# Weight tiles held behind the second x block, modulations spread between tiles, and forget rows handed to attention in two parts

### What does this kernel compute?

```python
h = modulate(rmsnorm(x, g_ffn1), sh1, sc1)
x = x + 0.5 * gt1[:, None, :] * swiglu(h, w_ffn1_in, w_ffn1_out)
h = modulate(rmsnorm(x, g_mix), sh2, sc2)
z = h @ w_in                                     # (B,T,IN_COLS)
q, k, v = heads(z[..., :OFF_K]), heads(z[..., OFF_K:OFF_V]), heads(z[..., OFF_V:OFF_F])
logf = log_sigmoid(z[..., OFF_F:OFF_B] + b_f)    # one forget value per head and frame
# attention: F = cumsum(logf over past and new frames)
s = einsum('bhqd,bhkd->bhqk', qb, k_all) * scale + (Fq[..., :, None] - F[..., None, :])
p = softmax(where(k_pos <= q_pos, s, -inf))
o = einsum('bhqk,bhkd->bhqd', p, v_all)
# gated short convolution, merge, w_out, and a second FFN follow
```

### Which lines change?

Opening: the ring issues only its first three tiles ahead of x block 1; the others are issued once block 1 has landed (GpSimd waits for it), and the loads of x blocks 2 to 4 are placed behind. In the loop of block 0 all squares of block 1 come at j=2, its sum at j=2, its modulations at j=4, 5 and 6.

Handover: each token block has its own buffers for the log values and for the split rows, in place of two taken in turn. The row loads of the first head pair come in two parts: columns 0 to 511 right behind block 0's store, the others behind block 4's. Scores of query and key block 0 wait for the first part alone.

```diff
-        FLFS = [fx(4096, 512), RX[0:16, 13312 // 4:13312 // 4 + 512]]
-        FHS = [...]
+        FLFA = rg16(2176, NT)
+        FHA = RG[0:16, 6528:6528 + 3 * NT].rearrange("p (r t) -> p r t", r=3)
...
-        ring.pump()
-        load_x(1, waits=[ada_early[(0, 3)][1].w])
-        x2_tok = load_x(2, waits=[ring.get(("w1i", 4))[1].w])
-        x3_tok = load_x(3, waits=[x2_tok])
-        load_x(4, waits=[x3_tok])
+        ring.pump(3)
+        x1_tok = load_x(1, waits=[ada_early[(0, 3)][1].w])
...
         P.dma("gpsimd", lambda e: e.dma_start(out=WF[:], in_=w_f), writes=[B_wf])
+        P.wait_only("gpsimd", [x1_tok])
+        ring.pump()
+        x2_tok = load_x(2, waits=[ring.get(("w1i", 4))[1].w])
+        x3_tok = load_x(3, waits=[x2_tok])
+        load_x(4, waits=[x3_tok])
...
-        PRE = [[[], [], many("sq", 0, 4), many("sq", 4, 8), [], many("mod", 0, 2), many("mod", 2, 5), many("mod", 5, 8)],
+        PRE = [[[], [], many("sq", 0, 8), [], many("mod", 0, 2), many("mod", 2, 5), many("mod", 5, 8), []],
...
-                if tb < 4 and j == (4, 1)[tb > 0]:
+                if tb < 4 and j == (2, 1)[tb > 0]:
                     n_stats(tb + 1)
...
-            FLF, B_flf = FLFS[tb % 2], B_flfs[tb % 2]
-            FH, B_fh = FHS[tb % 2], B_fhs[tb % 2]
+            FLF, B_flf = FLFA[:, t0:t0 + n], B_flfa[tb]
+            FH, B_fh = FHA[:, :, t0:t0 + n], B_fhs[tb]
...
             def sums():
-                if tb == 4:
-                    last_sums()
-                    row_loads(0)
-                    return
                 last_sums()
+                if tb == 0:
+                    row_loads(0, 0)
+                if tb == 4:
+                    row_loads(0, 1)
...
-        def row_loads(c):
+        def row_loads(c, part=None):
             st = c % 2
             q_ = "gpsimd" if c == 0 else "sync"
-            P.dma(q_, lambda e: e.dma_start(out=q_aug[st][64:65, :, :], in_=fd[0:1, 2 * c:2 * c + 2, :]),
-                  reads=B_fd + [B_qone[st]], writes=[B_qrow[st]])
...
+            lo, hi, bl, wr = {None: (0, NT, B_fd, (0, 1)), 0: (0, 512, B_fd[0:1], (0,)),
+                              1: (512, NT, B_fd[1:], (1,))}[part]
+            P.dma(q_, lambda e: e.dma_start(out=q_aug[st][64:65, :, lo:hi], in_=fd[0:1, 2 * c:2 * c + 2, lo:hi]),
+                  reads=bl + [B_qone[st]], writes=[B_qrow[st][i] for i in wr])
...
-                    mm(items, [B_k[st_][hh][i // 4], B_krow[st_], B_kone[st_], B_q[st_][hh][qb], B_qrow[st_],
-                               B_qone[st_], B_const], [PBB[b]])
+                    mm(items, [B_k[st_][hh][i // 4], B_krow[st_][i > 3], B_kone[st_], B_q[st_][hh][qb],
+                               B_qrow[st_][qb > 0], B_qone[st_], B_const], [PBB[b]])
```

More of the change, by code:

```diff
@@ L339, in build_program @@
         FR = fx(6144, 512)
-        FT1S = [fx(0, 512), RG[0:16, 1536:2560].bitcast(F32)]
-        FT2S = [fx(2048, 512), RG[0:16, 2560:3584].bitcast(F32)]
-        FLFS = [fx(4096, 512), RX[0:16, 13312 // 4:13312 // 4 + 512]]
+        rg16 = lambda off, n: RG[0:16, off:off + 2 * n].bitcast(F32)
+        FT1S = [fx(0, 512), rg16(14208, 512)]
+        FT2S = [fx(2048, 512), rg16(15232, 512)]
         FFB = [fx(8192, 512), fx(10240, 512)]
-        FHS = [RX[0:16, (2 * CH + 12288) // 4:(2 * CH + 12288) // 4 + 768].bitcast(BF16).rearrange(
-            "p (r t) -> p r t", r=3), RG[0:16, 0:1536].rearrange("p (r t) -> p r t", r=3)]
+        FLFA = rg16(2176, NT)
+        FHA = RG[0:16, 6528:6528 + 3 * NT].rearrange("p (r t) -> p r t", r=3)
         mv = RG[:, 0:8 * NT].rearrange("p (k t) -> p k t", k=8)
@@ L852, in build_program @@
         B_q = [[[Buf() for _ in range(5)] for _ in range(2)] for _ in range(2)]
-        B_qrow = [Buf() for _ in range(2)]
+        B_qrow = [[Buf(), Buf()] for _ in range(2)]
         B_k = [[[Buf() for _ in range(5)] for _ in range(2)] for _ in range(2)]
-        B_krow = [Buf() for _ in range(2)]
+        B_krow = [[Buf(), Buf()] for _ in range(2)]
         B_v = [[Buf() for _ in range(5)] for _ in range(2)]
@@ L863, in build_program @@
         B_ft1s, B_ft2s, B_fr = [Buf(), Buf()], [Buf(), Buf()], Buf()
-        B_fhs = [Buf(), Buf()]
-        B_flfs = [Buf(), Buf()]
+        B_fhs = [Buf() for _ in range(5)]
+        B_flfa = [Buf() for _ in range(5)]
         B_ff = [Buf(), Buf()]
@@ L878, in seed_set0 @@
         def seed_set0():
[L879 to L882, removed]
+            alias_seed(flat(B_q[0]) + (B_qrow[0] + [B_qone[0]]) + B_v[0] + [B_vone[0]], xcol(0))
+            alias_seed(flat(B_k[0]) + (B_krow[0] + [B_kone[0]]) + B_stg, xcol(1))
+            alias_seed([B_ft1s[0], B_ft2s[0], B_fr] + B_ff + B_ob, xcol(2))
         seed_set0()
-        alias_seed(flat(MB) + B_pt + [B_u, B_upad, B_fhs[1], B_ft1s[1], B_ft2s[1]], allg)
+        alias_seed(flat(MB) + B_pt + [B_u, B_upad, B_ft1s[1], B_ft2s[1]] + B_fhs + B_flfa, allg)
         alias_seed([B_kc, B_kcone] + B_kcrow, [WSB[0], WSB[1]])
@@ L920, in sums @@
             def sums():
+                last_sums()
+                if tb == 0:
+                    row_loads(0, 0)
                 if tb == 4:
-                    last_sums()
-                    row_loads(0)
-                    return
-                last_sums()
+                    row_loads(0, 1)
             def last_sums():
@@ L952, in pool @@
                 P.op("gpsimd", fn, writes=writes)
-            pool(lambda e: e.memset(q_aug[st][64:68, :, :].bitcast(F32), bfpair(1.0)), [B_qone[st], B_qrow[st]])
-            pool(lambda e: e.memset(k_aug[st][64:68, :, :].bitcast(F32), bfpair(-1.0)), [B_kone[st], B_krow[st]])
+            pool(lambda e: e.memset(q_aug[st][64:68, :, :].bitcast(F32), bfpair(1.0)), [B_qone[st]] + B_qrow[st])
+            pool(lambda e: e.memset(k_aug[st][64:68, :, :].bitcast(F32), bfpair(-1.0)), [B_kone[st]] + B_krow[st])
             pool(lambda e: e.memset(v_ext[st][:, :, :, 64:66].bitcast(F32), bfpair(2.0)), [B_vone[st]])
-        def row_loads(c):
+        def row_loads(c, part=None):
             st = c % 2
             q_ = "gpsimd" if c == 0 else "sync"
-            P.dma(q_, lambda e: e.dma_start(out=q_aug[st][64:65, :, :], in_=fd[0:1, 2 * c:2 * c + 2, :]),
-                  reads=B_fd + [B_qone[st]], writes=[B_qrow[st]])
-            P.dma(q_, lambda e: e.dma_start(out=k_aug[st][65:68, :, :], in_=fd[:, 2 * c:2 * c + 2, :]),
-                  reads=B_fd + [B_kone[st]], writes=[B_krow[st]])
+            lo, hi, bl, wr = {None: (0, NT, B_fd, (0, 1)), 0: (0, 512, B_fd[0:1], (0,)),
+                              1: (512, NT, B_fd[1:], (1,))}[part]
+            P.dma(q_, lambda e: e.dma_start(out=q_aug[st][64:65, :, lo:hi], in_=fd[0:1, 2 * c:2 * c + 2, lo:hi]),
+                  reads=bl + [B_qone[st]], writes=[B_qrow[st][i] for i in wr])
+            P.dma(q_, lambda e: e.dma_start(out=k_aug[st][65:68, :, lo:hi], in_=fd[:, 2 * c:2 * c + 2, lo:hi]),
+                  reads=bl + [B_kone[st]], writes=[B_krow[st][i] for i in wr])
         def cache_loads(c):
@@ L1315, in S @@
                         mm(items, [B_kc, B_kcrow[s], B_kcone] + [B_q[st_][hh][4] for hh in range(2)] +
-                           [B_qrow[st_], B_qone[st_]], [PBB[b]])
+                           [B_qrow[st_][1], B_qone[st_]], [PBB[b]])
                     else:
@@ L1321, in S @@
                         mm(items, [B_k[st_][hh][4] for hh in range(2)] + [B_q[st_][hh][4] for hh in range(2)] +
-                           [B_krow[st_], B_kone[st_], B_qrow[st_], B_qone[st_], B_const], [PBB[b]], skip=True)
+                           [B_krow[st_][1], B_kone[st_], B_qrow[st_][1], B_qone[st_], B_const], [PBB[b]], skip=True)
                 def E(part=part, box=box):
@@ L1413, in build_program @@
         run_mods(wrap(k_units(0, 2)), 8)
-        alias_seed(B_ta + flat(B_k[1]) + [B_krow[1], B_kone[1]], xcol(3) + xcol(4))
+        alias_seed(B_ta + flat(B_k[1]) + (B_krow[1] + [B_kone[1]]), xcol(3) + xcol(4))
         f_block(3)
@@ L1422, in build_program @@
             run_mods(wrap(q_units(0, tb, True)))
[L1423 to L1426, removed]
+        alias_seed(flat(B_q[1]) + (B_qrow[1] + [B_qone[1]]) + B_v[1] + [B_vone[1]],
+                   xcol(2) + [B_ft1s[0], B_ft2s[0], B_fr] + B_ff)
+        alias_seed(B_ob, B_ff + [B_fr])
+        alias_seed(flat(MB[1:]), B_fhs + B_flfa + [B_ft1s[1], B_ft2s[1]])
         const_rows(1)
@@ L1439, in reload_early @@
         def reload_early():
-            reload_x(0, flat(B_q[0]) + [B_qrow[0], B_qone[0], B_flfs[1]] + B_v[0] + [B_vone[0]])
-            reload_x(1, flat(B_k[0]) + [B_krow[0], B_kone[0]] + B_stg)
+            reload_x(0, flat(B_q[0]) + (B_qrow[0] + [B_qone[0]]) + B_v[0] + [B_vone[0]])
+            reload_x(1, flat(B_k[0]) + (B_krow[0] + [B_kone[0]]) + B_stg)
         LA = 2
@@ L1521, in build_program @@
         out_toks.append(P.dma("sync", lambda e: e.dma_start(out=cvo, in_=CVO[:, :]), reads=[B_cvo]))
-        reload_x(2, flat(B_q[1]) + [B_qrow[1], B_qone[1]] + B_v[1] + [B_vone[1]] + B_ob)
```

(3 more changed lines are left out.)

### What does the profiler show before the change?

The page is one execution under the profiler, slowest core; times in us unless marked ns, Lnnn a source line. Parts: engine busy times, 40 slices in busy tenths (PEclk is TensorE's granted clock), DMA queues, the critical chain, the costliest instruction groups (busy, mean ns, idle before and its releaser), DMA issues.

```text
span 1896.6 us, 35591 instructions; the slowest of 8 cores (1893.5 to 1896.6 us)
## 1 busy us (share of the span) xinstructions
PE 1805.8 (95%) x13360; PEld 962.7 (51%) x13360; DVE 764.0 (40%) x1405; ACT 768.2 (41%) x1492; POOL 136.1 (7%) x223
## 2 busy tenths in 40 slices
PE   3799999999998799999999999999999999999997
PEld 1245545554444465656565656665444444544443
DVE  1343233212466355545555555554642223322255
ACT  2463100111465566666565666665751110011132
POOL 2002000110005200000000000000000000000000
PEclk9899999999999899999999999999999999999999
DMA  9703603895127231323133322333232210422013
GB/s 177 195 4 60 104 1 58 142 159 82 56 101 156 58 82 36 83 35 83 35 84 52 88 51 66 68 115 79 79 60 42 34 29 1 78 34 41 10 67 123
DMA packets 42319, 137.92 MB, mean 73 GB/s; under 512 B 5497, under 2 KB 7913, under 8 KB 39049
## 3 DMA queue, kind: packets, MB, share of 16 engines
q0 software_dynamic: 25392, 81.03, 26.2%
q1 hardware_dynamic: 16760, 54.62, 8.1%
HBM read 180.18 MB, written 36.22 MB: 114 GB/s over the span
## 4 chain that ended last, share of the span: by engine, by line
PE 89%; DMA 4%; DVE 3%; issue 2%; ACT 1%; POOL 1%; DVEq 0%; ACTq 0%; POOLq 0%; SPq 0%
PE pb L463 85%; PE pb L461 4%; DMA RG<-w_ada 2%; DVE tw L639 1%; DMA RX<-xT 1%; DMA fd<-RX 1%; DVE RX L690 1%; PE pb L1269 0%; DVE RX L651 0%; ACT RG L473 0%; ACT tw L473 0%; POOL RX L551 0%; DMA RX<-fd 0%; DVE RG L676 0%; POOL RX L548 0%
## 5 line engine op out<-in xcount | busy, mean ns | idle before, releaser
L463 PE MATMUL pb<-H,wsall 128*128 128x512 bf16 (+1 forms) x5760 | 1151.7, 348 | 22.9 <-ACT H L473 9.6
L463 PEld LDWEIGHTS pb<-H,wsall 128*128 128x128 bf16 x5760 | 509.6, 98 | 517.7 <-issue 41.1
L473 ACT ACTIVATE tw<-pb 128x512 bf16<-128x512 f32 (+3 forms) x320 | 169.3, 533 | 652.3 <-PE pb L463 643.0
L473 ACT ACTIVATE RG<-pb 128x512 bf16<-128x512 f32 (+3 forms) x688 | 345.1, 532 | 179.9 <-PE pb L463 152.8
L463 PE MATMUL pb<-RG,wsall 128*128 128x512 bf16 (+1 forms) x2080 | 387.6, 348 | 2.2 <-DVE RX L690 1.8
L676 DVE TENSOR_TENSOR RG<-pb,tw 128x512 bf16<-128x512 f32 (+1 forms) x218 | 132.8, 611 | 477.1 <-PE pb L463 434.6
L463 PEld LDWEIGHTS pb<-RG,wsall 128*128 128x128 bf16 x2080 | 186.7, 98 | 200.7 <-issue 5.3
L463 PE MATMUL pb<-RX 68*128 68x512 bf16 (+3 forms) x640 | 215.3, 349 | 10.0 <-DMA RX<-fd 10.0
L461 PEld LDWEIGHTS pb<-RX,RG 128*128 128x128 bf16 x2176 | 139.2, 97 | 107.6 <-issue 6.7
L690 DVE SCALAR_TENSOR_TENSOR RX<-pb,DER,RX 128x512 f32<-128x512 f32 (+1 forms) x192 | 112.5, 595 | 187.6 <-PE pb L463 182.0
L461 PE MATMUL pb<-RX,RG 128*128 128x65 bf16 x2176 | 169.7, 193 | 2.6 <-ACT RG L473 2.2
(11 more groups left out here) (108 smaller groups left out, 707.4 us busy)
## 6 DMA issues: line engine op xcount, KB each, us to landing
wsall<-w_in POOLq DMA_DIRECT2D x32, 512.0 KB, 6.8
wsall<-w_ada POOLq DMA_DIRECT2D x28, 512.0 KB, 12.4
wsall<-w1i POOLq DMA_DIRECT2D x22, 512.0 KB, 18.2
wsall<-w2i POOLq DMA_DIRECT2D x22, 512.0 KB, 9.8
RX<-xT SPq DMA_DIRECT2D x4, 2048.0 KB
xs<-RX SPq DMA_DIRECT2D x4, 2048.0 KB
kT<-RX SPq DMA_DIRECT2D x32, 256.0 KB
vo<-RX SPq DMA_DIRECT2D x32, 256.0 KB
```

The costliest lines, as they stand in the source:

```text
L463: ins = e.matmul(o, lhsT=l, rhs=r, start=st, stop=sp)
L473: return P.op("scalar", lambda e: e.activation(out=out, in_=in_, func=func, **kw), reads=reads, writes=writes)
```

### How fast was the old version?

| | us |
|---|---|
| median of 3 runs | 1898.44 (1896.52 to 1899.95) |
| the profiled execution | 1898.12 |
| its span on the slowest core | 1896.6 (others from 1893.5) |
| TensorE (PE) busy | 1805.8, 95% of the span |
| ScalarE (ACT) busy | 768.2, 41% |
| VectorE (DVE) busy | 764.0, 40% |
| GpSimd (POOL) busy | 136.1, 7% |

### What did the forecast say?

The prediction took TensorE, 95% busy over the span, as the bound. Gains of 6.3 us (opening), 3.2 us (handover) and 0.5 us (clock) sum to 10 us, giving 1888.4 us, range 1881.5 to 1895.

### What happened to the run time?

The kernel needs nearly the same time, 0.24% less.

The changed kernel takes 1895.61 us (median of 13 runs) where the kernel before takes 1900.2 us beside it (13 runs). The ratio is 0.9976, 95% interval 0.9967 to 0.9986: faster by about 4.5 us, less than half of the 10 us forecast and just above the range. (In some runs of either kernel one die was granted a lower clock; the ratios leave those out.)

What follows compares the result with a forecast made beforehand.

Steps and rivals of the forecast that it cites:

- a named wait: Opening and handover: in each, TensorE stands idle for a named transfer, x block 1 or the forget rows.
- nothing later is touched: After the handover: nothing changes, and TensorE carries the gain of 10 us to the end.
- the opening, 6.3 us forecast: Opening: x block 1 lands near 54.5, modulations are hidden, and block 1's first tile comes near 76.5, 6.3 us earlier.
- the 9 us of the estimate: Opening: x block 1, sharing the queues with one weight tile, means 3 MB moved, 9 us from its issue.
- pace of the held weight tiles: Opening: weight tiles for j=3 to 6 start late, one about every 3 to 5 us; the last paces TensorE.
- the handover, 3.2 us and 0.5 us of clock forecast: Handover: about 3.2 of the 10 us wait for forget rows come out; regained clock adds 0.5 us.
- The 0.5 us for the clock: TensorE: a little granted clock is regained after shorter idles, 0.5 us.
- The step for the rest: Handover: row loads in GpSimd's stream wait for block 0's store, later splits follow; only about 3.2 us come out.
- the first scores free to start near 615: Handover: with block 0's rows coming alone, attention's first scores can start near 615.
- The forecast wait at the sample scores: Attention: second rows land near 631.5, so the rest of the 10 us becomes a new wait near 622.

### Why was the prediction wrong, and what it had right?

**The main cause of the outcome.** The change gained 4.5 us, and all of it comes from the opening: with the opening's part alone the kernel took 1896.1 us against 1900.6 (ratio 0.9977), with the handover's part alone 1900.5 against 1900.6 (1.0002). The gain needs both halves of the opening. With weight tiles held but the modulations left behind the last tiles the kernel took 1903.5 us against 1900.3; with the modulations spread but the tiles not held it took 1899.0 against 1900.3, and the last forget matmul came 2.4 us earlier where both halves bring 4.7. (The times of these last two kernels do not settle it: the intervals of their ratios are 0.998 to 1.0042 and 0.9964 to 1.0033. The marks of the traces do.) The early sum makes TensorE want x block 1 early; the held tiles make it land early, and the sum fills part of the time in which the weights are late.

**Right: both parts act on a named wait, and nothing later is touched.** The 8.87 us before block 1's first tile (8.9 to 9.2 over the cores) fell to nothing or at most 2.9 us, the 10.05 us for the forget rows vanished, and from the first score to the end the two kernels take the same to within 0.6 us on core 3.

**Mis-sized: the opening, 6.3 us forecast.** x block 1 was put at 54.5 and landed at 55.5, 10.0 us after its issue against the 9 us of the estimate: the weights left out of its way were worth what was reckoned. The Trainium skill (DMA: Bandwidth & Descriptors, "Issuing engines are not separate DMA queues") says that transfers started by different engines run on the same 16 DMA engines and interleave. The trace agrees: block 1, issued by SyncE, took 14.7 us beside the weight tiles issued by GpSimd, and 10.0 us with them held back.

The forecast had block 1's first tile at 76.5, 6.3 us earlier, at a pace of the held weight tiles that was the same for all cores. It came at 76.2 on cores 0 and 5, at 80.0 in the mean, and at 82.8 on the slowest core, 0.1 us earlier than before: 3.0 us in the mean, not 6.3. What failed is the pace of the held tiles. On four of the eight cores TensorE waited 2.2 to 3.3 us for weight tile 3, and on four 2.0 to 3.1 us for weight tile 6 (of 0 to 6). At the last forget matmul core 6, with one such wait, was 8.1 us ahead of its time before (592.5 to 584.4), core 1, with both, only 0.7, and the slowest core sets the time. The mean with the opening alone is 4.7 us, its time 4.5.

That it was 4.7 and not 3.0 has a cause that the forecast gave no term in the opening. In the kernel before TensorE came out of its idle 8.87 us at a granted clock of 0.51 (82.8 to 89.0, core 3), 1.2 GHz, and did 15 matmuls there; after the change it had 1.00 and did 30. By the sum of x block 2, two tiles later, the lead was 5.3 us in the mean. Some 1.2 us of it are lost again on the way to the handover; four cores show a wait of 0.8 to 2.5 us for VectorE at 92 to 96. So 4.5 us against 6.3 is in part luck: a start that was mis-sized by half was partly made up by a clock that was not counted.

**Failed: the handover, 3.2 us and 0.5 us of clock forecast, nothing measured.** The 0.5 us for the clock had no row behind it. The step for the rest was: GpSimd stands at the first row loads until block 0's store has landed, the splits come later, and this first costs at the sample scores near 622. GpSimd did stand, 8.79 us, and its last store left at 621.9 (624.5 forecast). But the forecast took GpSimd's lateness to reach TensorE only through the rows. It reached it much earlier, with a wait from 606.5 to 615.9, and through VectorE: the scans write one of two buffers in turn, so the scan of block 3 must wait until GpSimd has read block 1, and the scan of block 4 for block 2. The change had given each block its own buffers for log values and split rows, and left this pair as it was. VectorE waited 2.65 and 2.96 us there, the evictions stand behind the scans in its stream, and TensorE stood 9.40 us in the projections. Over the eight cores the stretch shrank from 34.7 to 34.2 us.

The forecast also took the 10.05 us as all due to the rows, with the first scores free to start near 615. They had another wait close behind: in the changed kernel the first score starts 0.25 us behind ScalarE's last eviction of the projections, on all eight cores. In the kernel before this eviction ended at 621.71, so without the rows the first score could have come near 622 (an estimate from these rows), not 615; only 5.0 of the 10.05 us were the rows' own, 4.2 in the mean over the cores. Counted from the last forget matmul and in the mean over the cores, that eviction ended 30.3 us behind it before the change and 33.9 us after. It came 3.6 us later, and this took nearly all of the 4.2.

Two further kernels show this path. With a scan buffer for each block, GpSimd standing as before, TensorE's wait in the projections fell from 9.4 to 3.3 us and the kernel took 1890.2 us (ratio 0.995). With two scan buffers but the first row loads issued behind block 2, when the store has long landed, it fell to 3.9 us and the ratio was 0.9953 (from two runs). Both take away one link of the same chain and both give about the same, 4.4 to 5 us. The forecast wait at the sample scores is real but came second: 2.46 us, once the first was gone.

**Why not the whole 9 us.** VectorE's two waits at the scans add up to 5.6 us, and that is about what came out: the first score came 5.4 us earlier with the row loads moved and 6.4 us earlier with the five buffers. What is left lies with other waits. VectorE stands some 6 us in its copy of the cached values until their load has landed (at 603.07 with the row loads moved). In the kernel before, VectorE stood at the same point of the program, 7.16 us until 603.53, but for a store of the log values whose buffer it needed: the buffer per block took away a wait that another one, ending within 2 us of it, replaced. That the rest would go if this copy stood elsewhere wasn't tried and isn't shown. And what ends last ahead of the first score is in both kernels again ScalarE's last eviction, for which TensorE stands 4.3 us in the mean with the row loads moved and 3.7 us with the five buffers. With the row loads moved ScalarE stood 2.78 us for an output store just before it and loaded a table for 1.28 us (core 6).

**The wait ahead of the row loads.** The Trainium skill (DMA: Bandwidth & Descriptors, section "Two DMAs through the same engine are not ordered") says to have the issuing engine wait on the first transfer's semaphore before it issues the one that depends on it. The kernel does so, and the trace shows the price where the issuing engine also computes: 8.79 us of GpSimd, with four blocks of splits behind it.

### What carries over to other kernels?

A load placed in the stream of an engine that also computes holds all of that engine's later work for as long as what the load waits for; put it where its condition has already come true. Before giving a chain its own buffer per block, list every buffer of the chain that is taken in turn: the one left over passes the delay on to the engine ahead of it. And before a wait is counted as a gain, look in the trace which other conditions of the waiting instruction, and which other waits of its engine, end within a few us of it, since they set what is really gained: here 4.2 us of 9.0 in the mean over the cores.

### What did the runs show that was not expected?

Two halves of one change can be worth less than nothing and little apart, and more together: in the mean of the last forget matmul the held ring alone costs 4.2 us, the spread modulations alone bring 2.4, both bring 4.7.

Cores with the same program and the same amount of data got the held weight tiles at quite different times: on core 5 of the changed kernel no wait for one, on core 1 two of 2.67 and 3.09 us, and the sum of block 2 at 83.1 and 91.6. In another kernel with the same opening other cores were the late ones. What decides this wasn't settled.

A long idle time is paid twice. Behind the 8.87 us in the opening block 1's first 16 matmuls of 512 columns took 6.4 us at a granted clock near 0.5; with that wait gone they took 3.45 us at 1.00. Removing the wait gave its second price back even on the core where the tile did not start earlier. The handover shows a smaller case: the same 16 matmuls, eight of 512 columns and eight of 128, took 4.42 us behind the wait of 9.40 us and 3.63 us behind one of 3.87 us.
